# Value projection of a four-layer decoder trunk: three column groups in the place of four, and five weight slots

### Which function is being tuned?

```python
q, k, v = jnp.split(h @ w_qkv, 3, axis=-1)          # h = rmsnorm(x, g)
log_f = jax.nn.log_sigmoid((h @ w_f + b_f))
cum = jnp.cumsum(log_f, axis=1)
logits = einsum('bqhd,bkhd->bhqk', q_i, k) * scale + (c_i[..., :, None] - cum_t[..., None, :])
p = softmax(where(key_pos <= qpos, logits, -1e30))
o = einsum('bhqk,bkhd->bqhd', p, v)                 # 16 heads of 64; then o @ w_o
```

### Which lines change?

The number of value columns stays 1024, and the gates' 16. They are cut otherwise: 400 columns in the x stage (three pairs and the gates), then a group of 384 columns behind p = 2 (pairs 3 to 5), and one of 256 within p = 7 (pairs 6 and 7). There is no group behind p = 4. So 192 matmuls and as many weight loads of PE fall away. The middle group takes its weights from three ring slots at once, as a moving operand of three pieces of 128 columns, and a unit of it holds 128 columns over all eight rows. It therefore needs all three units before its first matmul. The values have two homes (`values0` and `values2` at the old place, 12 KB and 8 KB, `values1` 12 KB behind `keys`). Ring A has five slots, the fifth in the place of half of `max_tmp`, whose two buffers shrink to what they hold; units 0 and 1 have places of their own, and units 2 to 6 are loaded when the x stage has ended. The third unit of the output projection waits for the weighted values of pair 5, since `values1` lies there.

```diff
-VQ = 256
-VG = VQ + HEADS
+V_WIDTHS = (384, 384, 256)
+V_FIRST = (0, 3, 6)
+V_BEHIND = 2
+VG = V_WIDTHS[0] + HEADS
...
-RING_A, RING_B = 4, 16
+RING_A, RING_B = 5, 16
...
-        if p in (2, 4):
-            order += [("v", p // 2, 0), ("v", p // 2, 1)]
-    order += [("v", 3, 0), ("v", 3, 1)]
+        if p == V_BEHIND:
+            order += [("v", 1, i) for i in range(3)]
+    order += [("v", 2, 0), ("v", 2, 1)]
...
-        v_sb = at("values", [P, NT * VQ], F32, VK)
+        v_sb = [at(f"values{g}", [P, NT * n], F32, VK + off) for g, (n, off) in enumerate(zip(V_WIDTHS, (0, 20 * KB, 0)))]
...
-        max_tmp = [at(f"max_tmp{i}", [P, NT * Q2 // 2], F32, LP + 18432 + 9216 * i) for i in range(2)]
+        max_tmp = [at(f"max_tmp{i}", [P, NT * Q2 // 2], F32, LP + 18432 + 4608 * i) for i in range(2)]
...
-        ring_a = [ring_slot(f"a{i}", RA + 8 * KB * i) for i in range(RING_A)]
-
-        a_places = [RA + 8 * KB * ((FIRST_B + i + RING_A - 1) % RING_A) for i in range(RING_A)]
+        A_PLACES = [RA + 8 * KB * i for i in range(4)] + [LP + 27648]
+        parts_a = at("w_parts_a", [P, 4 * 2048], F32R, RA)
+        ring_a = [(at(f"w_rawa{i}", [P, 1024], F32, off), parts_a[:, 2048 * i:2048 * i + 1024],
+                   parts_a[:, 2048 * i + 1024:2048 * (i + 1)]) for i, off in enumerate(A_PLACES[0:4])] + [ring_slot("a4", A_PLACES[4])]
+
+        def place_a(u):
+            return (u + 2) % RING_A
+
+        a_left = [u for u in range(FIRST_B - RING_A, FIRST_B) if place_a(u) < 4]
+        a_places = [A_PLACES[place_a(u)] for u in a_left]
         b_places = a_places[0:2] + [VK + 24 * KB, VK + 16 * KB] + a_places[2:4] + [XG + 8 * KB * i for i in range(8)]
         b_places += [VK, VK + 8 * KB]
         ring_b = [ring_slot(f"b{i}", off) for i, off in enumerate(b_places)]
...
-        slot_q0 = ring_slot("q0", LP + 18432)
+        slot_first = [ring_slot("k0", OT), ring_slot("q0", LP + 18432)]
...
-            if u == 1:
-                return slot_q0
-            return ring_a[(u + RING_A - 1) % RING_A] if u < FIRST_B else ring_b[(u - FIRST_B) % RING_B]
+            if u < 2:
+                return slot_first[u]
+            return ring_a[place_a(u)] if u < FIRST_B else ring_b[(u - FIRST_B) % RING_B]
```

SP, the splits, and the copies of the values:

```diff
-                    if u >= RING_A:
+                    if u >= RING_A + 2:
                         sp.wait_ge(*used(u - RING_A))
...
-                    s = w_in_a[(u + RING_A - 1) % RING_A]
+                    s = w_in_first[u] if u < 2 else w_in_a[place_a(u)]
...
-                        sp.wait_ge(*used(u - RING_A))
+                        sp.wait_ge(*used(a_left[b]))
...
-                        sp.wait_ge(row_done, 1)
+                        sp.wait_ge(pv_full, V_FIRST[2])
...
-                elif t == 0:
-                    act.wait_ge(pv_full, 2 * q)
-                act.activation(v_sb[:, t * VQ:(t + 1) * VQ], bank(proj_bank(n), VQ), ACT.Copy,
+                elif q == 2 and t == 0:
+                    act.wait_ge(pv_full, V_FIRST[1])
+                w = V_WIDTHS[q]
+                act.activation(v_sb[q][:, t * w:(t + 1) * w], bank(proj_bank(n), w), ACT.Copy,
                                scale=rstd_col[:, t:t + 1]).then_inc(v_done, 1)
...
-                    split_until(U["k", p + 1] + 3)
+                    split_until(U["k", p + 1] + (4 if p == V_BEHIND else 3))
...
+                    if p == V_BEHIND:
                         for t in range(NT):
-                            v_part(p // 2, t)
+                            v_part(1, t)
                             if t == 3:
-                                split_until(U["v", p // 2, 1] + 3)
+                                split_until(U["v", 1, 2] + 3)
...
-                    split_until(U["k", p + 1] + 3)
+                    split_until(U["k", p + 1] + (4 if p == V_BEHIND else 3))
                     sums(p)
                     attn_out(p - 1)
-                    if p in (2, 4):
-                        split_until(U["v", p // 2, 1] + 3)
+                    if p == V_BEHIND:
+                        split_until(U["v", 1, 2] + 3)
```

PE:

```diff
-                dst = bank(proj_bank(n), VQ)
-                u = U["v", q, k // 4]
-                _, lo, hi = slot_of(u)
-                c = slice(k % 4 * VQ, (k % 4 + 1) * VQ)
+                dst = bank(proj_bank(n), V_WIDTHS[q])
                 if k == 0:
...
-                if t == 0 and k % 4 == 0:
-                    pe.wait_ge(w_lo, u + 1)
-                pe.matmul(dst, xg_hi_t(k, t * P, P), hi[:, c], start=(k == 0), stop=False)
-                pe.matmul(dst, xg_lo_t(k, t * P, P), hi[:, c], start=False, stop=False)
-                mm = pe.matmul(dst, xg_hi_t(k, t * P, P), lo[:, c], start=False, stop=(k == KD - 1))
+                if q == 1:
+
+                    dst = dst.rearrange("p (s n) -> p s n", s=3)
+                    slots = parts_a[:, 0:3 * 2048].rearrange("p (s n) -> p s n", s=3)
+                    lo, hi = slots[:, :, k * P:(k + 1) * P], slots[:, :, 1024 + k * P:1024 + (k + 1) * P]
+                    if t == 0 and k == 0:
+                        pe.wait_ge(w_lo, U["v", 1, 2] + 1)
+                else:
+                    u = U["v", 2, k // 4]
+                    c = slice(k % 4 * V_WIDTHS[2], (k % 4 + 1) * V_WIDTHS[2])
+                    lo, hi = (w[:, c] for w in slot_of(u)[1:])
+                    if t == 0 and k % 4 == 0:
+                        pe.wait_ge(w_lo, u + 1)
+                pe.matmul(dst, xg_hi_t(k, t * P, P), hi, start=(k == 0), stop=False)
+                pe.matmul(dst, xg_lo_t(k, t * P, P), hi, start=False, stop=False)
+                mm = pe.matmul(dst, xg_hi_t(k, t * P, P), lo, start=False, stop=(k == KD - 1))
...
-
-                            pe.wait_ge(v_done, NT * (p // 2) + LATER_V_BANKS.index(2 * b + 1) + 1)
+                        if p == V_BEHIND + 1 and b < 2:
+
+                            pe.wait_ge(v_done, NT + LATER_V_BANKS.index(2 * b + 1) + 1)
...
+                g = max(i for i, first in enumerate(V_FIRST) if first <= p)
                 for t in range(NT):
 
-                    pe.wait_ge(v_done, NT * (p // 2) + t + 1 if p > 1 else NT)
+                    pe.wait_ge(v_done, NT * g + t + 1 if g else NT)
...
-                        c, q = t * VQ + p % 2 * P + half * HD, t * Q2 + half * QN
-                        mm = pe.matmul(out_v[half * HD:(half + 1) * HD, :], v_sb[:, c:c + HD], logit[p % 2][:, q:q + QN],
+                        c, q = t * V_WIDTHS[g] + (p - V_FIRST[g]) * P + half * HD, t * Q2 + half * QN
...
-                    if p in (2, 4):
+                    if p == V_BEHIND:
                         for t in range(NT):
-                            values(p // 2, t)
+                            values(1, t)
...
                     for t in range(2, NT):
-                        values(3, t)
```

More of the change, by code:

```diff
@@ L247, in build @@
         vg_hi_done, vg_lo_done = sem("w_vg_hi"), sem("w_vg_lo")
+        w_in_first = [sem(f"w_in_first{i}") for i in range(2)]
         w_in_a = [sem(f"w_in_a{i}") for i in range(RING_A)]
@@ L288, in build @@
             proj += [("k", p + 1, 0), ("q", p + 1), ("k", p + 1, 1)]
-            if p in (2, 4):
-                proj += [("v", p // 2, t) for t in range(NT)]
-        proj += [("v", 3, t) for t in range(NT)]
+            if p == V_BEHIND:
+                proj += [("v", 1, t) for t in range(NT)]
+        proj += [("v", 2, t) for t in range(NT)]
         PROJ = {name: n for n, name in enumerate(proj)}
@@ L650, in _ @@
                     for t in range(3):
[L651 removed]
+                        v_part(2, t)
                     probs(p, 0)
@@ L1331, in _ @@
                     for t in range(2, NT):
-                        values(3, t)
+                        values(2, t)
                     weighted_values(p - 1)
```

29 lines of the change are left out of this document (15 added, 14 removed).

### What does the profiler show before the change?

The page is one execution under the profiler, slowest core; times in us unless marked ns, Lnnn a source line. Parts: engine busy times, 40 slices in busy tenths (PEclk is TensorE's granted clock), DMA queues, the critical chain, the costliest instruction groups (busy, mean ns, idle before and its releaser), DMA issues.

```text
span 514.5 us, 8633 instructions; the slowest of 8 cores (511.6 to 514.5 us)
## 1 busy us (share of the span) xinstructions
PE 501.4 (97%) x3540; PEld 450.7 (88%) x3540; DVE 346.7 (67%) x470; ACT 331.7 (64%) x560; POOL 21.1 (4%) x30
## 2 busy tenths in 40 slices
PE   8999999999999999999999999999999999999994
PEld 5998868899888998889999999999999888888883
DVE  2964467631359107567288999985787877898873
ACT  5946784622764236655367899875556679897861
POOL 0000000000000000000000400000000000000000
PEclk9989999999999999999999999999999999999998
DMA  7912412110312021131299999878887499999951
GB/s 200 302 54 81 156 54 83 42 42 0 108 58 82 2 82 42 43 124 42 68 296 340 340 329 330 262 239 297 268 281 227 114 288 328 339 333 322 335 190 41
DMA packets 27430, 92.11 MB, mean 179 GB/s; under 512 B 3584, under 2 KB 5120, under 8 KB 27392
## 3 DMA queue, kind: packets, MB, share of 16 engines
q1 hardware_dynamic: 27104, 91.42, 54.7%
q10 hardware_dynamic: 288, 0.16, 0.1%
HBM read 91.04 MB, written 0.52 MB: 178 GB/s over the span
## 4 chain that ended last, share of the span: by engine, by line
PE 76%; DVE 16%; ACT 3%; issue 2%; DMA 2%; SPq 0%; DVEq 0%; ACTq 0%
PE acc L1251 10%; DVE w_lob L787 9%; PE acc L1166 6%; PE acc L1167 6%; PE acc L1168 5%; PE acc L1146 5%; PE acc L1147 4%; PE acc L1148 4%; PE acc L1254 4%; PE acc L1223 3%; PE acc L1466 3%; PE acc L1501 3%; PE acc L1499 3%; PE acc L1468 3%; PE acc L1500 3%; PE acc L1467 3%
## 5 line engine op out<-in xcount | busy, mean ns | idle before, releaser
L787 DVE TENSOR_TENSOR w_lob<-w_rawb,w_hib 128x1024 fp32r<-128x1024 f32 x138 | 164.2, 1231 | 20.5 <-ACT w_hib L514 20.2
L514 ACT ACTIVATE w_hib<-w_rawb 128x1024 fp32r<-128x1024 f32 x138 | 138.3, 1048 | 5.6 <-DMA w_rawb<-in_weights 5.5
L1251 PE MATMUL acc<-h_parts,w_hib 128*128 128x288 f32 x256 | 62.9, 336 | 0.8 <-DVE act_sb L1000 0.8
L1251 PE MATMUL acc<-hidden_parts,w_hib 128*128 128x288 f32 x256 | 63.0, 340 | 0.0
L588 ACT ACTIVATE logit<-acc,neg_decay_cols,key_scale 128x144 f32<-128x144 f32 x128 | 48.1, 485 | 17.0 <-PE acc L1223 16.9
L1254 PE MATMUL acc<-hidden_parts,w_lob 128*128 128x144 f32 x256 | 58.0, 232 | 0.0
L1254 PE MATMUL acc<-h_parts,w_lob 128*128 128x144 f32 x256 | 55.0, 235 | 0.6 <-DVE h_parts L986 0.6
L1146 PE MATMUL acc<-w_hia,x_gain_parts 128*128 128x256 f32 x192 | 54.8, 286 | 0.0
L1147 PE MATMUL acc<-w_hia,x_gain_parts 128*128 128x256 f32 x192 | 54.3, 283 | 0.0
L1148 PE MATMUL acc<-w_loa,x_gain_parts 128*128 128x256 f32 x192 | 54.3, 283 | 0.0
L1166 PE MATMUL acc<-x_gain_parts,w_hia 128*128 128x512 f32 x128 | 51.6, 403 | 0.0
(11 more groups left out here) (197 smaller groups left out, 1023.1 us busy)
## 6 DMA issues: line engine op xcount, KB each, us to landing
w_rawb<-in_weights SPq DMA_DIRECT2D x138, 512.0 KB, 9.0
w_rawa<-in_weights SPq DMA_DIRECT2D x21, 512.0 KB, 3.4
x_stage<-in_x_t SPq DMA_DIRECT2D x7, 512.0 KB, 11.0
w_vg_raw<-in_w_vg SPq DMA_DIRECT2D x7, 136.0 KB, 11.2
residual<-in_x_own SPq DMA_DIRECT2D x1, 576.0 KB, 6.0
w_rawq<-in_weights SPq DMA_DIRECT2D x1, 512.0 KB, 3.8
gain_row<-in_gain_out SPq DMA_DIRECT2D x1, 512.0 KB, 11.4
out<-y_nat SPq DMA_DIRECT2D x2, 256.0 KB, 2.2
```

The lines of the kernel that those rows point to most:

```text
L514: act.activation(hi[:, :], raw[:, :], ACT.Copy).then_inc(w_hi, 1)
L787: dve.tensor_tensor(lo[:, :], raw[:, :], hi[:, :].bitcast(F32), ALU.subtract).then_inc(w_lo, 1)
L1251: wide = lambda: pe.matmul(dst[:, 0:Q2], hi[:, w], src[:, k * Q2:(k + 1) * Q2], start=first, stop=last)
```

### How long did it take before?

| | us |
|---|---|
| median of 3 runs (lowest, highest) | 516.24 (515.06, 516.5) |
| the profiled execution | 516.25 |
| its span, core 3, the slowest | 514.5 |
| spans of the eight cores | 511.6 to 514.5 |
| PE busy | 501.4 (97%) |
| DVE busy | 346.7 (67%) |
| ACT busy | 331.7 (64%) |

### Faster or slower?

About level: a run takes 0.42% less time than it did.

The changed kernel takes 514.39 us (median of 8 runs, 513.99 to 515.08) against 516.91 us for the kernel before in the same set, a ratio of 0.9958, 95% interval 0.9944 to 0.9972: faster by 0.42%, just beyond what a measurement of this kernel can tell from no change. Runs in which a whole die ran at a lower clock are left out of every median and mean here, and of the one profile of that kind (before_three_idle, cores 2 and 3 at 0.81 from 441 us on) only the first 40 us are read. The profiled run took 514.02 us.

What follows compares the result with a forecast made beforehand. PE, busy without gaps, was taken to bound the kernel, so time is the sum of its pitches. Terms 1.45 + 9.0 - 0.33 + 10.24 + 0.55 - 23.22 = -2.31 took 516.25 to 513.9 us, range 512.6 to 516.1.

Steps and rivals of the forecast that it cites:

- The price of a matmul: On PE at 2.4 GHz: columns / 2.4 GHz plus a fixed 13.3 ns, whatever the width.
- items 2, 5: Rows 1 to 7 of the x stage at 400 columns, +9.0 us; V group 1 at 384 columns, +10.24 us.
- Rivals C and D: C: cost goes with columns, 516.5 us, chance 0.04. D: each further moving-operand piece costs 13.3 ns, 519.0 us, chance 0.05.
- Item 1: Row 0 of the x stage: 24 wider matmuls and a later start for larger weights, +1.45 us.
- I assume that the added columns land behind the rise: Row 0 of the x stage: added columns run at the full clock, 24 x 53.3 ns = 1.28 us.
- The clock behind the statistics: Half-rate stretch after the statistics on core 3, about 1.7 us lost, assumed to stay.
- rival B: No clock fall behind the statistics on the slowest core, as the 0.33 us wait goes; 513.3 us, chance 0.10.
- Items 4, 8: ACT's wider copies of V group 0, and SP's loads after the x stage: each predicted to change nothing.
- Item 6: Start of V group 1: PE waits for DVE's third low part, +0.55 us.
- Item 7: V group 2 gone: pair 4 takes 18.41 us like pair 3, instead of 41.63; -23.22 us.
- A: Another half-rate stretch, late rise in row 0 or fall at group 1's new wait; 1.7 us, 515.6 us, chance 0.17.
- E: x stays last and PE waits for wider weights through the first rows; about +1, 514.9 us, chance 0.07.

Runs made afterwards that it cites:

- before_three_idle: The kernel before, with three idle matmuls ahead of row 0 instead of two; 516.00 us, ratio to before 1.0008.
- up_halves_of_256: The changed kernel with second-layer up products' 512-column matmuls cut into two of 256, except first and last of a group; 515.70 us, ratio to before 1.0005.
- one_idle_in_row: The changed kernel with three idle matmuls first and high parts first in V group 1, now one idle matmul instead of two inside row 0; 511.43 us.

### Why the prediction came out as it did

The forecast was 513.9 us and the profiled run took 514.02, the median 514.39. The sum holds as a whole, but two of its terms were off, by 0.9 and 1.6 us in opposite directions, so that it came this close is in part luck.

- **The price of a matmul and items 2, 5:** right. 400 columns have a pitch of 181.7 ns in rows 1 to 6 (144 matmuls from 14.82 to 40.99) where 180.0 was worked out, 384 columns 173.5 where 173.3 was. up_halves_of_256 shows the 13.3 ns by itself. Rivals C and D are out: three pieces cost nothing that can be read. Of the 2.5 ns that the Trainium skill, page "TensorE: Matmul & The Clock Gate", section "Back-to-back issue gap", names beside the columns of an isolated matmul, the runs show nothing; they show 13.3.
- **Item 1, row 0, +1.45: mis-sized.** Row 1 starts at 14.82 on core 4 and started at 12.48 on core 3: +2.34. Of this 0.94 us is the later start of the row (7.05 against 6.11) and 1.40 the row itself (7.77 against 6.37 us). The step that failed is the later start: 0.36 us was worked out, and "half of it counts, since PE lies at half rate there". It was 0.94, and the rise to the full clock came about 1.0 us later too (the half-rate pitch ends at 10.5 us, before at 9.5), so all of it counted. "I assume that the added columns land behind the rise" didn't hold either, as 10 of the 24 matmuls are ahead of it, but that cost little: before, 14 were, and the row itself grew by 1.40 where 1.28 was worked out. Over all eight cores row 1 starts only 1.3 us later (12.18 to 13.45 on the mean): the term was near the mean, and the slowest core is what counts.
- **The clock behind the statistics, "I leave this in": wrong.** The fall was gone on every core, as rival B said; it had cost about 1.6 us on cores 0 and 3. The statistics remained, but the wait ahead of them went, and the runs show that the wait made the fall likelier. B's price of 0.6 us was read from core 1, which had no fall but a slow row 0 (row 1 at 12.91). The x stage grew by 9.81 us (37.37 to 47.18) where 10.12 were predicted: 0.9 too little in row 0, 0.2 too little in rows 1 to 6, and 1.5 too much from row 7 on, which is the clock.
- **Items 4, 8:** right, no wait of PE for either. **Item 6:** +0.55 predicted, 0.52 us of wait read, 0.57 us given back when it is taken away.
- **Item 7:** right, 18.4 us for pair 4. From the first keys to the end of the span 464.9 us are left of 477.1, 12.2 less; items 5 to 7 say 12.4.
- **Rivals A and B** both came true in a way, on different cores and in other places: a half-rate stretch in row 0 (on cores 4 and 6 a late rise, on core 0 a fall from 8.04 to 11.45), and no fall behind the statistics. But A called it another stretch, and core 3, from which the sum was made, had one there already: what is new is that it is 400 columns wide. **E**, PE waiting for row 1's weights, was all but hidden (0.23 us on core 2); it shows clearly only in one_idle_in_row.

What the prediction couldn't have seen from one profile is how often each accident comes: in about half of the runs of the kernel before a core has a span of 513.8 or more (a fall behind the statistics, or the slowest kind of row 0, as on core 1), and in all runs of the new one some span is in the long group. That row 0 was slow on four of eight cores it could have seen, had it read the other cores. On the slowest core the change therefore takes away one accident and makes another dearer; on the mean span the change gives 1.8 us (512.6 to 510.8), on the slowest core 1.9 to 2.5.

### What carries over to other kernels?

Where PE is never idle, price a change by the pitch: columns / clock plus a cost per matmul, with a floor for narrow ones. Widening matmuls was then worth that cost times the matmuls that went, 192 x 13.3 ns = 2.6 us here, less what the start of the program took back. Look at the start of the program and at each stretch of one-column matmuls separately: there a fraction of a microsecond of rest went with a loss of 1.2 to 2.1 us. A third idle matmul gave 0.6 us of mean span in the changed kernel and nothing in the kernel before, so such an edit is to be tried on the kernel at hand. And read all eight cores, since the time is that of the one core that had the accident.
